# Down weights of 64 experts issued from ScalarE's queue, and one tile turned ahead of the router's logits

**Trace summary.** One profiled execution on the slowest core, in us unless ns is written; L12 is line 12 of the kernel. 1 busy time (PEld: TensorE's weight loads), 2 busy tenths in 40 slices (PEclk: granted clock), 3 DMA queues, 4 the chain that ended last, 5 costly groups with the idle time before them and its releaser, 6 DMA issues.

```text
span 1198.4 us, 14824 instructions
## 1 busy us (share of the span) xinstructions
PE 1130.0 (94%) x5387; PEld 896.4 (75%) x5387; DVE 854.5 (71%) x978; ACT 760.8 (63%) x903; POOL 276.3 (23%) x175
## 2 busy tenths in 40 slices
PE   5999999999999999997599999999999999999997
PEld 4787778888888888886477777777777777777575
DVE  7589741333422624446899999999999999999774
ACT  6434752123322422225299999998999999999755
POOL 1021000000000401100135554443553344433100
PEclk9999999999999999996699999999999999999999
DMA  9102113322332143523689999999999999999521
GB/s 359 46 1 86 56 36 106 106 96 80 106 106 93 49 155 109 196 95 124 254 329 388 410 404 408 403 412 407 384 395 394 381 400 388 401 395 407 194 111 53
DMA packets 89271, 279.32 MB, mean 233 GB/s; under 512 B 16400, under 2 KB 50192, under 8 KB 63504
## 3 DMA queue, kind: packets, MB, share of 16 engines
q1 hardware_dynamic: 72480, 265.31, 57.0%
q0 software_dynamic: 9504, 8.42, 2.1%
q10 hardware_dynamic: 7248, 5.06, 1.4%
HBM read 283.46 MB, written 21.50 MB: 254 GB/s over the span
## 4 chain that ended last, share of the span: by engine, by line
PE 67%; DMA 17%; DVE 8%; ACT 4%; issue 3%; SPq 1%; POOLq 0%; DVEq 0%; ACTq 0%
DMA gu<-in_w_e_up_dram 14%; PE bank L1692 13%; PE bank L1690 13%; PE bank L1691 13%; PE bank L2019 5%; PE bank L2023 4%; DVE gu_lo L1534 4%; PE rows_bank L1690 3%; PE rows_bank L1691 3%; PE rows_bank L1692 3%; ACT gu_hi L946 2%; PE rows_bank L2011 2%; PE bank L1821 1%; PE rows_bank L1795 1%; PE bank L2031 1%
## 5 line engine op out<-in xcount | busy, mean ns | idle before, releaser
L1534 DVE TENSOR_TENSOR gu_lo<-gu,gu_hi 128x2048 fp32r<-128x2048 f32 x130 | 291.9, 2287 | 12.6 <-ACT gu_hi L946 11.7
L946 ACT ACTIVATE gu_hi<-gu 128x2048 fp32r<-128x2048 f32 x130 | 241.8, 1909 | 18.4 <-DMA gu<-in_w_e_up_dram 17.5
L1274 DVE TENSOR_TENSOR unit_lo<-unit_raw,unit_hi 128x2048 fp32r<-128x2048 f32 (+1 forms) x36 | 80.3, 2231 | 146.3 <-ACT unit_hi L837 146.3
L2019 PE MATMUL bank<-gu_hi,xs 128*128 128x512 f32 x520 | 138.2, 408 | 19.6 <-DVE xs L1547 19.0
L1540 DVE TENSOR_TENSOR dn_lo<-dn,dn_hi 128x2048 fp32r<-128x2048 f32 x65 | 148.3, 2281 | 1.1 <-ACT dn_hi L969 1.1
L837 ACT ACTIVATE unit_hi<-unit_raw 128x2048 fp32r<-128x2048 f32 (+1 forms) x36 | 65.5, 1821 | 127.7 <-PE bank L1692 106.9
L2023 PE MATMUL bank<-gu_lo,xs 128*128 128x512 f32 x520 | 129.1, 391 | 0.0
L2019 PEld LDWEIGHTS bank<-gu_hi,xs 128*128 128x128 f32 x520 | 93.8, 190 | 42.2 <-issue 20.3
L969 ACT ACTIVATE dn_hi<-dn 128x2048 fp32r<-128x2048 f32 x65 | 124.4, 1914 | 0.0
L621 POOL DMA_INDIRECT y_rows<-ysb,idx_y x33 | 56.7, 1719 | 260.6 <-ACT ysb L981 260.6
L2023 PEld LDWEIGHTS bank<-gu_lo,xs 128*128 128x128 f32 x520 | 97.8, 188 | 21.0
(11 more groups left out here) (430 smaller groups left out, 2285.3 us busy)
## 6 DMA issues: line engine op xcount, KB each, us to landing
gu<-in_w_e_gate_dram SPq DMA_DIRECT2D x65, 1024.0 KB, 9.4
gu<-in_w_e_up_dram SPq DMA_DIRECT2D x65, 1024.0 KB, 16.9
dn<-in_w_e_down_dram SPq DMA_DIRECT2D x65, 1024.0 KB, 12.5
unit_raw<-in_w_in_dram SPq DMA_DIRECT2D x20, 1024.0 KB, 5.0
unit_raw<-in_w_gproj_dram SPq DMA_DIRECT2D x8, 768.0 KB, 4.4
unit_raw<-in_w_mla_o_dram SPq DMA_DIRECT2D x4, 1024.0 KB, 4.6
unit_raw<-in_w_out_dram SPq DMA_DIRECT2D x4, 1024.0 KB, 4.8
wpg<-in_w_ple_gate_dram SPq DMA_DIRECT2D x4, 1024.0 KB, 16.1
```

The costliest lines, as they stand in the source:

```text
L946: act.activation(gu_hi[b][:, :, c].rearrange("p r k n -> p r (k n)"), gu[u][:, :, c].rearrange("p r k n -> p r (k n)"), ACT.Copy).then_inc ...
L1274: dve.tensor_tensor(unit_view(unit_lo[n % 2], n), unit_view(unit_raw[n % 3], n), unit_view(unit_hi[n % 2], n).bitcast(F32), ALU.subtract). ...
L1534: dve.tensor_tensor(*(m[:, :, c].rearrange("p r k n -> p r (k n)") for m in (gu_lo[u], gu[u])), gu_hi[u % 2][:, :, c].rearrange("p r k n - ...
L2019: pe.matmul(bank[GB[b]][:], xs2[b][:, k], gu_hi[b][:, :, k], start=(k == 0), stop=False)
```

**Timings so far.**

- median of 3 runs: 1201.46 us (1200.0 to 1202.4)
- the profiled execution, its span: 1201.27 us, 1198.4 us
- busy over the span: TensorE, VectorE, ScalarE: 1130.0 us, 854.5 us, 760.8 us
- ScalarE idle before its copies into `gu_hi` (L946, 130 of them): 18.4 us, of which 17.5 us for the `gu<-in_w_e_up_dram` transfers
- weight transfers from issue to landing, median: gate 9.4 us, up 16.9 us, down 12.5 us
- ScalarE's own hardware queue (q10): 5.06 MB; SyncE's (q1) 265.31 MB

**Reference program.**

```python
m = rmsnorm(h, g_moe[i]).reshape(B * S, D)
ids, wts = hierarchical_route(m, w_router_g[i], b_router_g[i], w_router_e[i], b_router_e[i])
h = h + moe_dispatch(m, ids, wts, w_e_gate[i], w_e_up[i], w_e_down[i]).reshape(B, S, D)
...
def expert_block(args):          # 64 experts, top 2 per token, D = 1024, D_EXPERT = 256
    xb, e = args
    hdn = jax.nn.silu(xb @ w_gate[e]) * (xb @ w_up[e])
    return hdn @ w_down[e]
```

**Change tried.** The address helper moves out of SyncE's program so that ScalarE can use it. SyncE no longer loads the down matrices of experts 4 to 63; ScalarE issues each of them behind its copy of the results of the expert that held the buffer. The down loads of experts 0 to 3 and of the extra block stay with SyncE. On TensorE, tile 3 is turned ahead of the logits of tiles 0 and 1, not behind them.

```diff
+        def matrix(e, r):
+            w = (w_e_gate, w_e_up, w_e_down)[r]
+            if isinstance(e, int):
+                return w[0, e].rearrange("(p k) n -> p (k n)", p=P)
+            return w[0, bass.ds(e, 1)].rearrange("a (p k) n -> p (a k n)", p=P)
...
@@ SyncE, for e = 4 .. 63
                     sp.wait_ge(gu_mm, e - (NBUF - 1))
                     load_gate_up(e, u)
-                    sp.wait_ge(y_mm, e - (NBUF - 1))
-                    load_down(e, u)
...
@@ ScalarE, expert_step(i, u)
                 down_top(e, u, i)
                 if n != 0:
                     result_out(e - 1, u1 % 2, u1 // 2, 16 * i1)
+                if n != 0 and (n is None or n + NBUF - 1 < NE):
+                    act.dma_start(dn[u1][:].rearrange("p k n -> p (k n)"), matrix(e + NBUF - 1, 2)).then_inc(dn_in[u1], 16)
                 silu_step(e, u % 2)
...
@@ TensorE
             turn_second(0)
             turn_second(1)
             turn_second(2)
+            turn_second(3)
             route(0)
             route(1)
-            turn_second(3)
             route(2)
             route(3)
```

More of the change, by code:

```diff
@@ L437, in _ @@
                 sp.dma_start(unit_view(unit_raw[n % 3], n), units[n]).then_inc(unit_in[n % 3], 16)
[L439 to L444, removed]
             def load_gate_up(e, u):
```

**Estimate beforehand.** It took weight transfers and engines as nearly level in the expert loop, with queues close to saturated. Routing 2.0 us plus first experts 2.5 us made 4.5 us saved: 1201.5 - 4.5 = 1197.0 us, range 1188 to 1208 us.

**Outcome.** The kernel now needs 0.7% less time.

The changed kernel took 1193.59 us (1189.65 to 1194.89, 5 runs) against 1202.18 us before in the same session: ratio 0.993 (0.9915 to 0.9945), 8.6 us faster. Run again in another session it took 1193.97 us against 1199.5 us: 0.995 (0.9934 to 0.9966). Together that is 5.5 to 8.6 us. The profiled executions have spans of 1198.4 us (before) and 1191.5 us (after), 6.9 us apart.

A forecast was written before the change was run, and what follows sets the result against it.

The forecast's parts named there:

- The forecast sum: Whole kernel: 2.0 us from routing plus 2.5 us at the first experts, 4.5 us saved, giving 1197.0 us.
- the turn: Routing stage: tile 3 turned in TensorE's 1.02 us wait before the logits, about 2 us off the path to the last logits.
- the queue: Expert loop: down loads leave SyncE's order, gate and up loads start about 4 us sooner; about 2.5 us gained at first experts.
- longer queueing: Expert loop: with the queues full, most of the about 4 us earlier start of gate and up loads is spent queued.
- an early fill: First experts of the loop: queues still have room there, so the earlier issue pays about 2.5 us.
- a better use of the transfers: Expert loop: the earlier issue also pays in filling the gap between 391 and 408 GB/s.
- The fear that ScalarE would pace the loop: Expert loop: an issue costs ScalarE 0.6 us, not 0.33, adding 20 us; 1212 us in all; slower had chance 0.25.
- the slack: ScalarE's 17.5 us idle before its `gu_hi` copies, about 0.27 us per expert, roughly eaten by 20 us of issues.
- an unchanged loop rate: Expert loop: its rate was counted as unchanged, 8.4 us per expert, as ScalarE's added issues roughly eat its idle time.

**Why the time fell by more than predicted.**

**The main cause.** The gain comes from turning tile 3 ahead of the router's logits. With that change alone the kernel took 1195.55 us against 1200.85 us (ratio 0.9959, 0.9944 to 0.9973); with both changes the ratio was 0.995 (0.9934 to 0.9966) over 12 runs and 0.993 over a first 5. With only the down loads moved to ScalarE's queue it was 0.9993 (0.9979 to 1.0006).

**The forecast sum was near by luck.** It had 4.5 us, 2 from the turn and 2.5 from the queue, and 5.5 to 8.6 us were measured. Tile 3 turned ahead and nothing else changed brought 5.3 us, and the queue nothing that can be measured, so one term was too small and the other too large, and the errors offset each other in part.

**The turn was predicted at 2 us by the idle time that it fills, and that term was too small.** The direction and the mechanism (work moved into TensorE's idle microsecond) held. The step that failed is that it summed only the turn, with its duration at the lower clock, and took the logits' durations as given. In the profiled execution of the kernel before, the granted clock fell to 0.50 shortly after 550.5 us, behind an idle time of 1.02 us at 547 to 548 us, and the rest of the logits ran at half speed. In that of the changed kernel it stayed at 1.00 until the logits were done, and they were read 5.94 us earlier. From 548 us to the last logits TensorE spent 13.2 us before, of which 1.6 us were the turn, and 7.4 us after; so about 4 us are the clock, about 1.6 us the turn that went away from there.

**The clock is one part of the gain, not all of it.** With the idle time filled by transposes that nobody uses, and tile 3 still turned late, the clock stayed full in the profile, the last logits came at 556.3 us, and the kernel took 0.9981 (0.9971 to 0.9991) of before. Half of the 5.3 us by which its first expert's product came later than in the changed kernel was held back on ScalarE: its exponential of the logits waited for ScalarE's own list, which starts with tile 3, and ran at 560.19 us against 557.59 us in the changed kernel. The other half lies behind it, in a gather of rows that took 6.0 us and not 4.3, and in a first product that took 6.3 us and not 5.2, more of it at the lower clock; why the gather took longer is open. With a wait of 1.1 to 1.2 us put ahead of the logits of the changed kernel, the profile had the clock at 0.50 and the last logits at 561.9 us, and the ratio was 0.9977 (0.9964 to 0.9991), 2.7 us slower than with tile 3 turned ahead and nothing else changed. Here the wait cost more than its own length.

**What holds the clock is not settled.** With tile 3 turned ahead and nothing else changed, it fell in the profiled execution although TensorE had idled for only 0.1 us before the logits. A count over all timed executions helps. Each lists the mean granted clock of its whole span, and these means lie at 0.977 to 0.987. Of the kernels without the idle time (both changes; both with 128 KB more to move per expert; only tile 3 turned ahead; unused transposes in the idle time) 31 of 44 executions were at 0.984 or above; of those with it (the kernel before; only the queue changed; both changes with the wait put in) 19 of 74. The mean is a rough sign of the fall among the logits, as it takes in the rest of the span too: it is right for seven of the eight profiles, and the one with the idle time filled had 0.982 with the clock full until the last logits. By this sign the idle time makes the fall likelier. That the fall can come without it, one profile shows; that it does not always follow, the 19 suggest.

How much of the measured gain is the clock's is not shown either. At 0.984 or above the kernel before had a median of 1200.9 us (9 executions), below it 1200.8 us (26); with tile 3 turned ahead and nothing else changed, 1194.9 us (8) and 1196.3 us (4). At either level the turn brought 4.5 us or more. In the other session the kernel before had 1198.2 us (4) and 1200.1 us (14), so there the time does go with the clock.

The Trainium skill, "TensorE: Matmul & The Clock Gate", section "What's actually happening", says that TensorE's activity is watched in a window that runs free of the kernel, so that the point of a change shifts from run to run. The fall at about 550.5 us in the profile of the kernel before and at about 552 us in three others, one of them with the same TensorE program (only the queue changed), agrees with that; no run here proves it.

**The other queue was predicted at 2.5 us and brought nothing that can be measured.** The prediction said rightly that with full queues most of the earlier issue becomes longer queueing: the up transfers, issued about 4 us sooner, took 20.9 us to land and not 16.9, and four experts cost 33.6 us as against 33.5. The step that failed is the remainder, an early fill and a better use of the transfers. The rate at 900 to 950 us stayed at 388 GB/s (391 before), and the steps from the first to the last expert lasted 523.52 us and, in a second profile, 521.92 us (523.78 before). With 128 KB more to move per expert, and no work for the compute engines, they lasted 535.11 us. So past its start the transfers set the loop's length, and an issue that comes earlier only waits longer. At its start, where the forecast saw room in the queues, the compute engines set it: the first 16 expert steps took 8.0 us each before and after, and with the added 128 KB too, so loads that land earlier have nothing to speed up there.

The Trainium skill, "DMA: Bandwidth & Descriptors", section "Rules for kernel authors", says that spreading transfers over several issuing engines does not raise the bandwidth, since all use the same 16 engines. The traces agree: 399 GB/s from 700 to 1060 us after, 398 before.

**The fear that ScalarE would pace the loop was not borne out.** Issuing the down loads was priced at 0.33 to 0.6 us an expert against 0.27 us of idle time. The issue took 0.34 us but ran beside the copies in front of it: the next instruction started 0.03 us after them. ScalarE's idle time before its `gu_hi` copies for want of up weights stayed at 16.5 us (17.5 before), so the slack was not eaten. The forecast of an unchanged loop rate was right, but not because the issue ate the slack.

**What stays open:** each kernel has one profile, the changed one two, and medians of different sessions differ by up to 2.7 us for the kernel before (1199.5 to 1202.18 us). The split of the 5.5 to 8.6 us into clock, order on TensorE and order on ScalarE is read from single executions and is not a measured share.

**What to carry to other kernels.**

Read the granted clock in the stretch where work is to be moved: where it falls behind an idle microsecond, filling that microsecond can be worth more than its length (2.3 us here, and an added wait of 1.1 to 1.2 us cost 2.7 us), and the slow instructions' durations are not a constant to be summed. Then look for who else waits for the moved work; here ScalarE's list did. Time such a change over many executions and with its parts apart: one profile with only tile 3 turned ahead showed 2.3 us at the first product, and 12 executions 5.3 us. Where the queues stand at 0.98 share or more, as here, expect that a transfer issued earlier mostly waits longer; compare the landing times and the length of the whole circle, not the time of the issue.

**What the hardware showed that was not expected.**

- The clock can fall in the midst of dense matmuls. With tile 3 turned ahead and nothing else changed, TensorE was busy for 1.88 of the 2.0 us ahead of 549.0 us and then throughout to 552.5 us; the window from 550.5 us had 0.87 and the next 0.50, while the changed kernel, with the same TensorE program, held 1.00 in both of its profiled executions.
- A DMA issue in ScalarE's program (0.34 us) runs beside copies that stand in front of it: issued at 701.54 us, with two copies from 701.65 to 702.72 us and the next instruction at 702.75 us.
- Two queues with waiting transfers shared the same total. The down loads on the second queue landed sooner (9.4 us, 12.5 before), and the up loads paid for it (20.9 us, 16.9 before).
